# A two-layer streaming encoder step on one core: third attention blocks at full width, sampled keys split 96 + 96, layers written out

## The diff under test

`turned` takes a transpose for every source wider than 64 columns. The third block of "kv" becomes a block of 128 columns: `stage` is widened to 384 columns, with the columns behind the tokens set to zero once; behind the tokens in `kT` lie cached keys. The sampled queries' 192 keys are cut 96 + 96 (`SPAN`): the 64 own rows with the first 32 cached ones, and the other 96 cached ones. `vcache` so holds cached rows 32 to 127, and two new loads in GpSimd's queue bring rows 0 to 31 into `kv[64:96, 2]`; the values of all pairs wait for them (`first_rows_in`). In the second layer these loads wait until the first layer's last unit is through, since `kv` shares its memory with the feed-forward. The two blocks of probabilities that go with them are 96 columns each, and ScalarE takes them out with one copy instead of two. In "scores" the sampled queries stand right behind L795's matmuls and ahead of the full-width ones, and their bank is claimed first of the three. The loops over layers and the `If`s are written out as Python, so each engine's program holds both layers; the additions to `gate_pass` and the clearing of chain semaphores go.

```diff
@@ turned, kv, turn
-                if cols == P:
+                if cols > HD:
                     return pe.transpose(out, src, id32[0:rows, 0:rows])
...
-                        w = P if t < 2 else TS
-                        mm = turned(b[0:w, t * P:(t + 1) * P], src[:, t * P:t * P + w])
+                        mm = turned(b[:, t * P:(t + 1) * P], src[:, t * P:(t + 1) * P])
...
-                    turned(b[:, 0:P], pr[:, 6 * P + TS:6 * P + TS + PAST])
-                    done(turned(b[0:TS, P:2 * P], pr[:, 6 * P:6 * P + TS]))
+                    for k in range(2):
+                        c0 = 6 * P + k * SPAN
+                        mm = turned(b[0:SPAN, k * P:(k + 1) * P], pr[:, c0:c0 + SPAN])
+                    done(mm)
@@ scores
+                own = claim(l, ("s2", p))
+                for hd in range(2):
+                    rows = slice(hd * HD, (hd + 1) * HD)
+                    sampled = pe.matmul(own[rows, 0:TS + PAST], qT[rows, p, TP:TOK], k[rows, TP:KEYS],
+                                        start=True, stop=not fox)
...
-                b = claim(l, ("s2", p))
-                settled()
@@ values
-                         (lambda v, vc: vcache[:, vc], lambda hd: probs_t[:, 2, hd * TS:(hd + 1) * TS], TP, TOK, False,
-                          False),
...
+                         (lambda v, vc: kv[0:SPAN, 2, v], lambda hd: probs_t[0:SPAN, 2, hd * TS:(hd + 1) * TS],
+                          TP, TOK, False, False),
+                         (lambda v, vc: vcache[0:SPAN, vc],
+                          lambda hd: probs_t[0:SPAN, 2, P + hd * TS:P + (hd + 1) * TS], TP, TOK, False, True)]
@@ USES
-"scores": ("s0", "s1", "s2")
+"scores": ("s2", "s0", "s1")
@@ GpSimd
-            with pool.Fori(0, DEPTH) as l:
+            for l in range(DEPTH):
+
+                if l > 0:
+                    pool.wait_ge(unit_used, SLOTS + unit_n(l, 0))
+                for cols, name in ((slice(P, 2 * P), "cache_swa_v"), (slice(6 * P, 10 * P), "cache_fox_v")):
+                    pool.dma_start(kv[TS:SPAN, 2, cols],
+                                   A[name][l, 0, 0:SPAN - TS].rearrange("t h d -> t (h d)")).then_inc(first_rows_in, 16)
@@ VectorE (and alike on TensorE, ScalarE, SyncE)
-            with dve.Fori(0, DEPTH) as l:
+            for l in range(DEPTH):
...
-                dve.sem_inc(gate_pass, 1)
-                dve.sem_clear(dve_chain)
-                chain[0] = 0
```

More of the change, by code:

```diff
@@ L187 @@
             continue
-        USES += [(k, _i) for k in {"logf": (), "rope": (), "sums": (), "root": (), "soften": (), "scores": ("s0", "s1", "s2"), "turn": ("t0", "t1", "t2"),
+        USES += [(k, _i) for k in {"logf": (), "rope": (), "sums": (), "root": (), "soften": (), "scores": ("s2", "s0", "s1"), "turn": ("t0", "t1", "t2"),
                                    "values": ("o",), "norm": ("mean", "square")}.get(_s, (_s,))]
@@ L299, in build @@
         logf_t = sb("logf_t", [P, 3, NH])
[L301 removed]
+        TURN = 3 * P
+        stage = sb("stage", [P, 2, TURN])
         roped_a = sb("roped_a", [P, TOK])
@@ L478, in cached_values @@
                 for cols, name in ((slice(0, P), "cache_swa_v"), (slice(P, 5 * P), "cache_fox_v")):
-                    sp.dma_start(vcache[:, cols], A[name][l, 0].rearrange("t h d -> t (h d)")).then_inc(vcache_in, 16)
-            with sp.Fori(0, DEPTH) as l:
+                    sp.dma_start(vcache[0:SPAN, cols],
+                                 A[name][l, 0, SPAN - TS:PAST].rearrange("t h d -> t (h d)")).then_inc(vcache_in, 16)
+            for l in range(DEPTH):
                 for u in range(NU):
@@ L795, in scores @@
                     pe.matmul(b[:, P:3 * P], qT[rows, p, P:TP], k[rows, 0:TP], start=False, stop=False)
+                own = claim(l, ("s2", p))
[3 more added lines that the diff above has]
+                                        start=True, stop=not fox)
+                if fox:
+                    pe.matmul(own[:, 0:TS + PAST], cb[0:72, CB_SELS + (p - 4) * P:CB_SELS + (p - 3) * P],
+                              fparts[:, 3 * P:3 * P + TS + PAST], start=False, stop=False)
+                    sampled = pe.matmul(own[:, 0:TS + PAST], id16, cb[:, CB_SMP:CB_SMP + TS + PAST], start=False,
+                                        stop=True)
+                done(sampled)
                 for hd, b in enumerate(outs):
@@ L803, in scores @@
                     done(pe.matmul(b[:, 0:3 * P], id16, cb[:, mask:mask + 3 * P], start=False, stop=True))
-                b = claim(l, ("s2", p))
-                settled()
-                for hd in range(2):
-                    rows = slice(hd * HD, (hd + 1) * HD)
-                    mm = pe.matmul(b[rows, 0:TS + PAST], qT[rows, p, TP:TOK], k[rows, TP:KEYS],
-                                   start=True, stop=not fox)
-                if fox:
-                    pe.matmul(b[:, 0:TS + PAST], cb[0:72, CB_SELS + (p - 4) * P:CB_SELS + (p - 3) * P],
-                              fparts[:, 3 * P:3 * P + TS + PAST], start=False, stop=False)
-                    mm = pe.matmul(b[:, 0:TS + PAST], id16, cb[:, CB_SMP:CB_SMP + TS + PAST], start=False, stop=True)
-                done(mm)
             def values(l, p):
@@ L855, in _ @@
                 done(mm)
-            with pe.Fori(0, DEPTH) as l:
-                with pe.If(l > 0):
+            for l in range(DEPTH):
+                if l > 0:
                     for kind, i in SCHEDULE[TOP]:
@@ L861, in _ @@
                     group(l, 0, GROUP)
-                with pe.Else():
+                else:
                     for u in range(GROUP):
@@ L942, in after @@
                         swap(l, 0, b, 1.0)
-                    sc.copy(stage[:, k, :], b[:, 0:TOK]).then_inc(copied, 1)
+                    sc.copy(stage[:, k, 0:TOK], b[:, 0:TOK]).then_inc(copied, 1)
                 elif kind in ("ga", "gb"):
@@ L1040, in step @@
                     act.wait_ge(spare_done, v)
-                    sc.copy(probs_t[:, 2, 0:P], b[:, 0:P])
-                    sc.copy(probs_t[0:TS, 2, P:2 * P], b[0:TS, P:2 * P]).then_inc(turned_act, 1)
+                    sc.copy(probs_t[0:SPAN, 2, 0:2 * P], b[0:SPAN, 0:2 * P]).then_inc(turned_act, 1)
                 elif kind == "values":
@@ L1089, in step @@
                     else:
-                        with act.If(l < DEPTH - 1):
+                        if l < DEPTH - 1:
                             hi_part(l + 1, 3)
                             split_tiles()
-                        with act.Else():
+                        else:
                             output_tiles()
-            act.wait_ge(set_once, 5)
+            act.wait_ge(set_once, 6)
             sc.copy(warm[:], eps_t[:])
@@ L1110, in _ @@
                 hi_part(0, u)
-            with act.Fori(0, DEPTH) as l:
+            for l in range(DEPTH):
                 act.wait_ge(x_hi_made, KC * (2 * l + 1))
-                act.sem_inc(gate_pass, 1)
-                act.sem_clear(act_chain)
-                chain[0] = 0
                 sc.activation(warm[:], eps_t[:], ACT.Exp)
@@ L1436, in step @@
                     else:
-                        with dve.If(l < DEPTH - 1):
+                        if l < DEPTH - 1:
                             split_tiles()
                             lo_part(l + 1, 3)
-                        with dve.Else():
+                        else:
                             output_tiles()
```

22 lines of the change are left out of this document (6 added, 16 removed).

## The computation

```python
def fox_prompt(q, k, v, logf):            # branch B; 8 heads of 64
    s = einsum('bqhd,bshd->bhqs', qs, k) * SCALE
    s = s + Fq[..., :, None] - Ft[..., None, :]      # F: running sum of log forget
    s = where(kpos <= qpos, s, NEG)
    p = softmax(s);  return einsum('bhqs,bshd->bqhd', p, v)

# branch A: rotary keys and queries, a window of chunks, a sink per head
# sampled tokens: the same with keys and values [cache of 128 rows, 64 own rows]
ka_all = concatenate([cache_swa_k, ka], axis=1)      # 192 keys for 64 queries
y = (sigmoid(ga) * (oa @ w_pa) + sigmoid(gb) * (ob @ w_pb)) @ w_o
x = layer_norm(ALPHA * x + y)
x = layer_norm(ALPHA * x + (gelu(conv3(x @ w_gate)) * (x @ w_up)) @ w_down)
```

## Baseline

| | before |
|---|---|
| runs, median (lowest to highest) | 979.98 us (977.78 to 980.3) |
| span of the profiled execution | 979.4 us |
| TensorE busy | 953.2 us, 97% of the span, 6526 instructions |
| VectorE busy | 603.3 us, 62% |
| ScalarE busy | 509.4 us, 52% |
| GpSimd busy | 20.0 us, 2% |
| mean granted TensorE clock | 0.986 |
| DMA | 133.18 MB, mean 136 GB/s |

### One profiled run, no edit

One profiled execution on the slowest core, in us unless ns is written; L12 is line 12 of the kernel. 1 busy time (PEld: TensorE's weight loads), 2 busy tenths in 40 slices (PEclk: granted clock), 3 DMA queues, 4 the chain that ended last, 5 costly groups with the idle time before them and its releaser, 6 DMA issues.

```text
span 979.4 us, 18915 instructions
## 1 busy us (share of the span) xinstructions
PE 953.2 (97%) x6526; PEld 902.9 (92%) x6526; DVE 603.3 (62%) x1210; ACT 509.4 (52%) x979; POOL 20.0 (2%) x35
## 2 busy tenths in 40 slices
PE   6999999999999999999889999999999999999996
PEld 5988889999899999999789888899989999999993
DVE  3765545477876656546576665447787656564544
ACT  3863544434855555533377545444467555553323
POOL 1000000000000000000000000000000000000000
PEclk9999999999999999999989999999999999999996
DMA  9744433454365454544733453435527454545411
GB/s 255 187 118 125 130 93 108 132 155 127 117 176 164 135 166 131 161 141 141 179 89 101 116 141 97 117 108 151 152 65 215 140 158 144 155 136 161 146 52 54
DMA packets 257794, 133.18 MB, mean 136 GB/s; under 512 B 22391, under 2 KB 254875, under 8 KB 257563
## 3 DMA queue, kind: packets, MB, share of 16 engines
q1 hardware_dynamic: 256058, 126.95, 46.3%
q0 software_dynamic: 1632, 4.93, 1.4%
HBM read 127.42 MB, written 4.57 MB: 135 GB/s over the span
## 4 chain that ended last, share of the span: by engine, by line
PE 94%; DVE 3%; ACT 1%; issue 1%; DMA 1%; SPq 0%; DVEq 0%; ACTq 0%
PE bank L619 27%; PE bank L621 27%; PE bank L620 27%; PE bank L689 3%; PE bank L841 2%; PE bank L690 2%; DVE roped_b L1399 1%; PE bank L808 1%; PE bank L635 1%; PE bank L638 1%; PE bank L795 1%; PE bank L792 1%; PE bank L641 1%; PE bank L803 1%; DMA gates<-in_x_sample 1%
## 5 line engine op out<-in xcount | busy, mean ns | idle before, releaser
L619 PE MATMUL bank<-act_hi,w_hi 128*128 128x320 f32 x1312 | 412.8, 315 | 3.0 <-DVE w_lo L1166 2.8
L620 PE MATMUL bank<-act_lo,w_hi 128*128 128x320 f32 x1312 | 406.6, 310 | 0.0
L621 PE MATMUL bank<-act_hi,w_lo 128*128 128x320 f32 x1312 | 406.6, 310 | 0.0
L1166 DVE TENSOR_TENSOR w_lo<-raw,w_hi 128x1024 fp32r<-128x1024 f32 (+1 forms) x236 | 283.5, 1203 | 111.1 <-ACT w_hi L909 110.2
L909 ACT CAST w_hi<-raw 128x1024 fp32r<-128x1024 f32 (+1 forms) x236 | 244.2, 1035 | 142.2 <-PE bank L621 136.2
L619 PEld LDWEIGHTS bank<-act_hi,w_hi 128*128 128x128 f32 x1312 | 247.6, 189 | 10.1 <-issue 5.7
L620 PEld LDWEIGHTS bank<-act_lo,w_hi 128*128 128x128 f32 x1312 | 247.7, 189 | 0.2
L621 PEld LDWEIGHTS bank<-act_hi,w_lo 128*128 128x128 f32 x1312 | 247.5, 189 | 0.0
L619 PE MATMUL bank<-h_hi,w_hi 128*128 128x320 f32 x352 | 109.4, 311 | 0.0
L621 PE MATMUL bank<-h_hi,w_lo 128*128 128x320 f32 x352 | 108.8, 309 | 0.0
L620 PE MATMUL bank<-h_lo,w_hi 128*128 128x320 f32 x352 | 108.8, 309 | 0.0
(11 more groups left out here) (201 smaller groups left out, 1011.4 us busy)
## 6 DMA issues: line engine op xcount, KB each, us to landing
raw<-in_w_in SPq DMA_DIRECT2D x62, 512.0 KB, 3.9
raw<-in_w_gate SPq DMA_DIRECT2D x44, 512.0 KB, 3.9
raw<-in_w_up SPq DMA_DIRECT2D x44, 512.0 KB, 4.7
raw<-in_w_down SPq DMA_DIRECT2D x32, 448.0 KB, 3.5
raw<-in_w_o SPq DMA_DIRECT2D x16, 512.0 KB, 3.7
raw<-in_w_down SPq DMA_DIRECT2D x16, 512.0 KB, 3.7
raw<-in_w_in SPq DMA_DIRECT2D x16, 256.0 KB, 4.4
raw<-in_w_pa SPq DMA_DIRECT2D x32, 128.0 KB, 2.8
```

What stands on the lines that cost most here:

```text
L619: pe.matmul(out, wh, hi[:, k0 + c, :], start=begin and c == 0, stop=False)
L620: pe.matmul(out, wh, lo[:, k0 + c, :], start=False, stop=False)
L621: mm = pe.matmul(out, wl, hi[:, k0 + c, :], start=False, stop=end and c == n_chunks - 1)
L1166: ve.tensor_tensor(w_lo[:, slot, :, :].rearrange("p c e -> p (c e)")[:, 0:w], raw[:, slot, 0:w], hi.bitcast(F32), ALU.subtract).then_inc(l ...
```

## Measured

The edit saved 1.6% of the run time.

The changed kernel took 964.17 us (median of four runs, 963.47 to 965.23) against 979.98 before. The ratio is 0.9842, 95% interval 0.9828 to 0.9856: 15.8 us faster, where 19.85 were forecast. It lies inside the range, 4.1 us above the point. In a second job five runs of the same kernel had a median of 960.65 us (959.96 to 964.32) against 980.17, ratio 0.9813 (0.9790 to 0.9836). The two medians are not scatter around one value: each run lists its granted clock, and of the nine runs six had 0.983 to 0.985 and took 963.5 to 965.2 us, three had 0.988 to 0.991 and took 960.0 to 960.7. Only two of the nine were traced, both of the six. What makes this difference is the main thing the experiments are about.

A forecast was written before the change was run, and what follows sets the result against it. TensorE's queue order was taken to bound the kernel (94% of the chain). Terms 6.3 - 0.5 + 2.1 + 2.7 + 2.9 + 0.2 + 5.7 + 0.45 = 19.85 us gave 960.1 us, range 956.0 to 968.8.

The forecast's parts named there:

- rival (b): Under each layer's first norm the shorter fill lets TensorE's clock fall: 1.5 us lost per layer, 963.1 us; chance 0.20.
- wait ahead of the second pair's scores: Behind each layer's first turn, the first score matmul waits for both turned banks' copies: 0.25 us lost, twice, -0.5 us.
- Part 1: Turning probabilities: 96-column transposes stay full-width, 0.45 us saved in each of fourteen turns, 6.3 us.
- Part 2: Sampled queries' scores moved ahead of the full-width ones: 0.17 us saved in eight pairs, 0.09 in eight, 2.1 us.
- The open price: In scores, the step from 64-row to 64x64 shape behind L795, shown by no row: charged an entry of about 0.1 us.
- Part 3: Sampled queries' values: keys cut 96 + 96 remove the 64x64 matmuls, 0.17 us saved sixteen times, 2.7 us.
- Part 4: Third key and value blocks become 128-column transposes: ten value blocks save 2.9 us, "tails" 0.2, key blocks nothing.
- the ten key blocks: Key blocks filling TensorE's wait for the first norm: the norm hides them, so their cheaper form was costed at nothing.
- Part 5: Layers written out: VectorE's loop-end wait and the low clock behind it go, 5.7 us; the last branch, 0.45 us.
- rival (a): At the layer's end VectorE waits again for the second layer's code; 5.7 us not gained, 965.8 us; chance 0.13.
- (c): Blocks of 96 columns change shape as 64 do, so turns save 0.05 us and values nothing: 968.4 us; chance 0.05.
- (d): Longer instruction streams make engines wait for code inside a layer, 3.16 us each; slower from the seventh; chance 0.05.

The follow-up runs named there:

- the layers alone: The kernel before with only the layers written out in place of the loops, without additions to gate_pass or clearing of chains: 973.05 us, ratio 0.9937.
- the other kernel with loops: The kernel before with its loops kept and everything else of the change to turns, scores, values, key and value blocks: 968.52 us, ratio 0.9882.

## Looking back

### Why the prediction held, and where it missed

The range held. The terms for the data path, the loop's end and the last branch came out within some 0.4 us each. One thing stood in the wrong place: the fall of the clock under the first norms was rival (b), with a chance of 0.20. Both traces of the changed kernel have it under both norms, and by their clock and time six of nine runs met it in full. The other three took 960.0 to 960.7 us against 960.1 forecast; none of them was traced, so which falls they were spared is not shown. That they lie so near the point is in part luck: a gain of 2.1 us at the start, which was not in the sum, stands against a base from a trace slower than the median (below). The terms, measured between equal matmuls of the two traces, read some matmuls into the unit behind each step:

| step | forecast, us | trace, us |
|---|---|---|
| 14 turns ahead of a unit | 6.3 | 14 x 0.45 = 6.2 |
| wait ahead of the second pair's scores (with these scores' own gain, -0.2) | -0.2 | -0.3 |
| scores of the other 14 pairs | 1.8 | 6 x 0.19 + 8 x 0.13 = 2.2 |
| values | 2.7 | 16 x 0.14 = 2.3 |
| key and value blocks | 2.9 | 2.6 |
| "tails" | 0.2 | 0.2 |
| layers written out | 5.7 | 5.5 |
| branch at the end | 0.45 | 0.5 |
| register instruction ahead of one unit behind each first norm | 0 (beside other work) | 2 x 0.2 = 0.4 |
| clock under the first norms | 0 (rival (b): -3.0) | -1.4 - 2.6 = -4.0 |
| the program's start | not in the sum | +2.1 |

These add up to the 17.7 us between the two spans.

*Part 1.* The 0.11 for 96 columns and the 0.15 behind them stand in the row of eight. The wait ahead of the second pair's scores was set a little too small: 0.05 was taken for the handover from VectorE, and the row shows 0.15.

*Part 2.* The open price, the step from the 64-row shape to 64 x 64, is what was chosen: L799 starts 0.53 behind the first of L795's four matmuls, as L803 did before. The other four pairs gained more than forecast, 0.13 instead of 0.09 by the two traces and 0.12 by the run with the sampled scores last.

*Part 3* was 0.03 a pair too high.

*Part 4.* Blocks ahead of units, turns and scores gained what was forecast (0.45, 0.41, 0.26 each); that is by the shifts alone, since no run undid the value blocks by themselves. The block ahead of the values, an estimate of 0.10 saved, cost 0.1 instead, the size of the entry that a transpose ahead of 64-column matmuls brings and the old 64-column block did not have. The wrong step is the sentence on the ten key blocks. "The norm hides them" is true of their own duration; what was costed at nothing there, and only as a rival, is that they were themselves a cover. The kernel before kept TensorE busy under the norm with blocks that were slow, and the two runs that fill the gap, with the old blocks or with work that nobody reads, have a median 4.2 and 4.3 us under the changed kernel's first four. The rival's price was a quarter too small: it took 1.5 a layer, and the low clock cost 1.4 and 2.6, since in the second layer it lasted twice as long, 6.8 us where the first had 3.4. It also put one wait where there are two; the fifth key tile has to wait for a bank.

*Part 5* held for the wait at the loop's end, TensorE's behind it, and the clock. That all other register instructions lie beside other work was not so: behind each first norm 0.2 us went with one, in the changed kernel and in that with the layers alone. Against rival (a) stand the changed kernel and the kernel with the layers alone. The figure of 108 ns from the Trainium skill (Advanced Engine Details and Errata, Control Flow Timing) does not describe this loop's end: VectorE stood 3.16 us there, and 3.33 with the new path. The stand lies behind the branch, and blocks of instructions are loaded in its first part; that the loading is its cause was not tested.

*The base.* The sum went from a span of 979.4 to the median by adding 0.5. The runs of the later jobs list time and span of each run, and a run takes 1.5 to 2.0 us more than its span. So the traced execution of before was, by estimate, one of about 981.2 us, some 1.2 above the median: its clock was 0.986, and the runs of before spread over 0.986 to 0.991 and 977.4 to 981.7 us. A sum made from a trace of low clock counts as a gain what about half of the runs of before, by their clock, never lost. This takes 1.2 us from the 17.7 that the two traces show, and 0.7 more goes since the traced run of after was the fastest of its four: 15.8.

*The start.* The changed kernel's first wide matmul begins at 13.89 us, that of before at 15.63, because the tokens' transposes wait for their loads; nothing in the prediction spoke of it. By the twentieth microsecond the 1.7 us have become 2.1. In the other kernel with loops it began at 15.15, in the eleven other traces without loops at 13.8 to 14.9. That loops delay the start is likely and was not tested by itself.

*Rivals (c) and (d)* did not occur. In the trace of after TensorE, VectorE and ScalarE have no wait over 0.2 us put down to "issue"; in that of before they have 3.4, 3.2 and 2.0, each at the layer's end.

### What to carry to other kernels

Before making work under a wait cheaper, ask what else that work does: here slow blocks kept TensorE's clock up across a norm, and making them fast cost about 4 us, in full in two runs of three, until cheap filler took their place. Hold the clock steady with fillers before comparing small edits; the runs of one kernel then lay within 2.3 us instead of 5.3, and edits of 2 to 3 us can be told apart. A loop around a long body is worth a look at the engine that everyone waits for: where its branch stands on the path, writing the two passes out gave 5.5 us.

### What the runs showed that was not expected

- Transposes kept the granted clock at 1.00 as well as matmuls did, at a place where it fell in each trace without a filler (957.68 against 957.36 us). At the program's end, nearly 9 us of the output's tiles without a gap did not bring it back.
- The same program meets the low clock in one run and not in the next: nine runs of the changed kernel, six at 0.983 to 0.985, three at 0.988 to 0.991, 963.5 to 965.2 against 960.0 to 960.7 us. What decides it in a run was not found.
- The end of the program was bound by the clock, too: at half clock a tile of the output took 1.24 us on TensorE, at full clock 0.80 with ScalarE's pace, and 27 matmuls for nobody were worth 2.2 us by the medians.
- At the end of a loop over a long body VectorE stood 3.6 us between the branch back (498.2) and the next instruction (501.8), where another branch was followed within 0.2.
